# Two chained transformer blocks: four stage transitions reordered, the softmax's division and the recurrence's gate products issued later

### Which function is being tuned?

```python
def rmsnorm(x, g):
    x32 = x.astype(jnp.float32)
    y = x32 * lax.rsqrt(jnp.mean(x32 * x32, axis=-1, keepdims=True) + EPS)
    return (y * g.astype(jnp.float32)).astype(x.dtype)

def first_block(...):
        h = rmsnorm(x, norm_attn[l])
        ...                                   # three kinds of attention, 32 heads
        x = x + jnp.concatenate([o_a, o_b, o_c], axis=-1) @ w_out[l]
        h = rmsnorm(x, norm_mlp[l])
        x = x + conv_ffn(h, w_up[l], conv_w[l], conv_b[l], w_down[l])   # D_FF = 5632
    return rmsnorm(x, norm_final)

def rglru_branch(...):
    xc = lax.conv_general_dilated(x_r, ...) + conv_b
    xb = xc.reshape(B, S, RNN_BLOCKS, RNN_BLOCK_DIM)
    r = jax.nn.sigmoid(jnp.einsum('bshi,hij->bshj', xb, w_rg_a) + b_rg_a).reshape(B, S, C)
    i = jax.nn.sigmoid(jnp.einsum('bshi,hij->bshj', xb, w_rg_x) + b_rg_x).reshape(B, S, C)
    log_a = -LRU_C * r.astype(jnp.float32) * jax.nn.softplus(-lru_lambda.astype(jnp.float32))
    a = jnp.exp(log_a)
    mult = jnp.sqrt(-jnp.expm1(2.0 * log_a))
    ...
    b = mult * (i * xc).astype(jnp.float32)
    ...                                       # h_t = a_t h_(t-1) + b_t along the sequence
    y = h.astype(x_r.dtype) * jax.nn.gelu(y_r)
    return y @ w_rnn_o

def second_block(...):
        n = rms_norm(h, attn_norm[l])
        ...
        y_attn = mla_branch(...)              # 16 heads of softmax attention
        y_rnn = rglru_branch(...)
        h = h + (g_attn * y_attn + g_rnn * y_rnn) @ w_out[l]
        h = h + peer_ffn(...)                 # scores of 16384 experts, top 16 of each of 8 heads
        gate = jax.nn.sigmoid(rms_norm(h, ple_norm[l]) @ w_ple_gate[l])
        h = h + gate * (p[l] @ w_ple_proj[l])
    return rms_norm(h, final_norm)
```

### What does the change do?

At the start, the sixteen tiles of x are all raised (high and low halves) before any of them is squared, and pieces 2 and 3 are split after the first and the second four squares. In `weave`, the sum and the division of a softmax become a step of their own, `shares`, issued after the next job's front, and the second attention stage goes from lag 1 to lag 2. The hidden tiles of the feed-forward block, 44 in all, are taken as 4, 8, 8, 8, 8, 8 instead of 8, 8, 8, 8, 8, 4. In `recurrent`, the two gate products of a tile are issued two pieces later than before, and the steps after them (`rec2`, `rec3`) at three and four pieces, for one tile at a time instead of two. The load of p and the making of its halves go from the end of the expert-score stage to its start.

```diff
@@ -380,12 +380,12 @@
             raised(N1, k, xt[k])
         if c < 2:
             step("early", c, c)
-        for k in range(4 * c - 4, 4 * c):
-            if c:
-                squared(N1, k, xt[k])
-    for k in range(12, 16):
-        squared(N1, k, xt[k])
-    step("early", 3, 3)
+    low(N1)
+    for c in range(4):
+        for k in range(4 * c, 4 * c + 4):
+            squared(N1, k, xt[k])
+        if c < 2:
+            step("early", 3, 2 + c)
     ht = scale(N1, 4)["keys"]
     tq, tk, tv = [None] * 12, [None] * 12, {}
 
@@ -490,7 +490,7 @@
     def weave(jobs, front, back, fillers, lag=2):
         todo = [list(f) + [0, None][len(f) - 2:] for f in fillers]
         rounds, total = len(jobs) + lag + 1, sum(f[1] for f in todo)
-        now = [None]
+        now, behind = [None], []
 
         def advance(n, most, due):
             while most > 0 and (todo or now[0]):
@@ -511,10 +511,14 @@
                 back(jobs[n - lag - 1])
             if lag <= n < len(jobs) + lag:
                 transposed(jobs[n - lag])
+            if 0 < n <= len(jobs):
+                behind.append(jobs[n - 1])
             if n < len(jobs):
                 while any(f[3] is not None and f[3] <= n for f in todo + [now[0]] * (now[0] is not None)):
                     advance(n, 1, True)
                 front(jobs[n])
+            while behind:
+                step("shares", behind.pop(0))
             left = sum(f[1] for f in todo) + (now[0][1] if now[0] else 0)
             advance(n, left - total * (rounds - 1 - n) // rounds, False)
         while todo or now[0]:
@@ -583,7 +587,7 @@
         todo.append((to_k(D["w_in"], 22 + j, j, room), 2))
         if j % 2:
             todo.append((to_v(3 + j // 2, 128 * (j - 1), room), 4))
-    weave(jobs, front, back, todo, 1)
+    weave(jobs, front, back, todo, 2)
 
     step("mark", "h_read")
     h_free = [("P", "h_read"), ("V", "h_read")]
@@ -658,27 +662,25 @@
                 step("clear", n, zero, ("ff", n))
         later(1, joined)
 
-    def down(c, f, keys, N=None):
+    def down(c, first, f, keys, N=None):
         m = len(keys)
         flush()
         for n in range(16):
-            go(residual([D["w_down"][n, :, c * COLS:c * COLS + m * 128]], f.ap, keys, n))
+            go(residual([D["w_down"][n, :, 128 * first:128 * (first + m)]], f.ap, keys, n))
             if N and n:
                 prepare(N, n - 1, xt[n - 1])
         step("mark", f"down{c}")
         f.free = [("P", f"down{c}")]
 
-    before = None
+    before, first = None, 0
     for c in range(6):
         f, keys = FF.next(), []
-        ffree = list(f.free)
-        for k in range(8 if c < 5 else 4):
-            if k == 0:
-                ffree = list(f.free)
-            up(8 * c + k, f, k, keys, ffree)
+        ffree, m = list(f.free), 4 if c == 0 else 8
+        for k in range(m):
+            up(first + k, f, k, keys, ffree)
             if k == 1 and before:
                 down(*before)
-        before = (c, f, keys)
+        before, first = (c, first, f, keys), first + m
     flush()
     step("mark", "ups")
     N4 = prenorm("gfa", XT, 16, H, [("P", "ups")], twice=("norm_final", RT, [("V", "ups")]))
@@ -760,7 +762,7 @@
     kp_key = []
     go(roped(halved(D["w_kr"], 0), H, n4, kp, [], lambda i, key: kp_key.append(key), N4))
     step("lambda")
-    yt, pair = [None] * 16, []
+    yt = [None] * 16
     square = SQ.next()
     square_free = list(square.free)
     a2, square.free = square.ap, [("rec_w", 15)]
@@ -773,17 +775,16 @@
                         xc=sr.ap[0], u=sr.ap[2], ufree=sr_free, bfree=sr_free)
         yield from linT(halved(D["w_yr"], j), H, n4, "yr", j, norm=N4, made=lambda i, key: got.append(key),
                         u=sr.ap[3], ufree=sr_free, bfree=sr_free)
-        s = PP.next()
-        step("rec", j, sr.ap, rw.ap, got[0], got[1], s.ap, list(s.free), sr_free)
+        def gated():
+            s = PP.next()
+            step("rec", j, sr.ap, rw.ap, got[0], got[1], s.ap, list(s.free), sr_free)
+            s.free = [("rec_r", j)]
+        later(2, gated)
+        later(3, lambda: step("rec2", ((j, sr.ap),), a2, square_free))
+        later(4, lambda: step("rec3", ((j, sr.ap),)))
         rw.free = [("rg", j)]
-        s.free = [("rec_r", j)]
         yt[j] = ("y", j)
         sr.free = [yt[j]]
-        pair.append((j, sr.ap))
-        if j % 2 == 0 or j == 15:
-            later(1, lambda two=tuple(pair): step("rec2", two, a2, square_free))
-            later(2, lambda two=tuple(pair): step("rec3", two))
-            pair.clear()
 
     go(recurrent(0))
     go(recurrent(1))
@@ -923,6 +924,7 @@
     hsm = al(8)
     ppT = [al(S) for _ in range(2)]
     step("load_sk")
+    step("load_pp")
     tpq = [None] * 16
 
     def to_pq(n):
@@ -995,11 +997,9 @@
 
     go(to_pq(0))
     go(to_pq(1))
-    together([(to_pq(n), 2) for n in range(2, 16)] + [(scores_of(e), 2) for e in range(128)], heads_in(), 0.6)
-    step("load_pp")
     for k in range(2):
         step("halves", ("pp", k), PQ, k, ppT[k], [("pp_in",)])
-
+    together([(to_pq(n), 2) for n in range(2, 16)] + [(scores_of(e), 2) for e in range(128)], heads_in(), 0.6)
     GA = Ring([Slot([work[:, 2048 * i + 1024 * j:2048 * i + 1024 * j + 1024].rearrange("p (g t) -> p g t", t=S)
                      for j in range(2)], i) for i in range(3)])
     for b in GA.slots:
@@ -1964,12 +1964,16 @@
                 q.wait_ge(*V.now())
                 if len(parts) == 1:
                     e.tensor_scalar(c[:, 3:4], c[:, 0:1], -scale, None, ALU.mult).then_inc(*V.up(("mx", id_)))
-                    q.wait_ge(*done(("e", id_, 0)))
-                    e.reciprocal(c[:, 7:8], c[:, 4:5]).then_inc(*V.up())
                 else:
                     e.tensor_reduce(c[:, 3:4], c[:, 0:len(parts)], AX, ALU.max, negate=True
                                     ).then_inc(*V.up(("mx", id_)))
-                    q.wait_ge(*done(("e", id_, len(parts) - 1)))
+            elif k == "shares":
+                job = s[1]
+                parts, c, id_, nk = job["parts"], job["c"].ap, job["id"], (job["i"] + 1) * 128
+                q.wait_ge(*done(("e", id_, len(parts) - 1)))
+                if len(parts) == 1:
+                    e.reciprocal(c[:, 7:8], c[:, 4:5]).then_inc(*V.up())
+                else:
                     e.tensor_reduce(c[:, 7:8], c[:, 4:4 + len(parts)], AX, ALU.add).then_inc(*V.up())
                     q.wait_ge(*V.now())
                     e.reciprocal(c[:, 7:8], c[:, 7:8]).then_inc(*V.up())
```

### What does the profiler show before the change?

One profiled execution on the slowest core, in us unless ns is written; L12 is line 12 of the kernel. 1 busy time (PEld: TensorE's weight loads), 2 busy tenths in 40 slices (PEclk: granted clock), 3 DMA queues, 4 the chain that ended last, 5 costly groups with the idle time before them and its releaser, 6 DMA issues.

```text
span 4046.0 us, 66982 instructions
## 1 busy us (share of the span) xinstructions
PE 3886.3 (96%) x28202; PEld 3645.7 (90%) x28202; DVE 2491.1 (62%) x4328; ACT 1870.9 (46%) x2717; POOL 651.0 (16%) x474
## 2 busy tenths in 40 slices
PE   7999999999999899997999999999999999999998
PEld 6877889999999888887999999999999888888878
DVE  4465566666666666766555567777545455555566
ACT  3333355445444555555444445555444344444454
POOL 1000010000000300000000138888810000000011
PEclk8999999999999899998999999999999999999999
DMA  5523346666666444444665668888876677777754
GB/s 168 165 87 127 103 142 218 209 217 218 212 195 186 136 145 141 125 142 130 184 187 184 187 179 194 206 204 199 213 236 204 201 230 240 229 239 230 239 161 136
DMA packets 266348, 743.46 MB, mean 184 GB/s; under 512 B 60413, under 2 KB 87453, under 8 KB 265918
## 3 DMA queue, kind: packets, MB, share of 16 engines
q1 hardware_dynamic: 215358, 688.69, 54.6%
q0 software_dynamic: 50688, 50.49, 6.0%
HBM read 703.23 MB, written 35.83 MB: 183 GB/s over the span
## 4 chain that ended last, share of the span: by engine, by line
PE 89%; DVE 4%; ACT 4%; issue 1%; DMA 1%; POOL 1%; SPq 0%; DVEq 0%; ACTq 0%; POOLq 0%
PE ps L1255 64%; PE ps L1439 18%; PE ps L1264 2%; DVE spl L1809 2%; PE ps L1364 2%; ACT sph L1532 1%; PE ps L1392 1%; PE ps L1374 1%; POOL total L2174 0%; DVE t L1820 0%; ACT hcat L1543 0%; DVE t L2070 0%; DMA raw<-in_w_in 0%; ACT L1637 0%; DMA raw<-in_w_kdup 0%
## 5 line engine op out<-in xcount | busy, mean ns | idle before, releaser
L1255 PE MATMUL ps<-hcat,sph 128*128 128x256 f32 x11840 | 2174.9, 287 | 55.7 <-DVE spl L1809 13.1
L1532 ACT ACTIVATE sph<-raw 128x1024 fp32r<-128x1024 f32 (+1 forms) x1292 | 1331.2, 1033 | 1625.8 <-PE ps L1255 1170.6
L1809 DVE TENSOR_TENSOR spl<-raw,sph 128x1024 fp32r<-128x1024 f32 (+1 forms) x1292 | 1550.7, 1202 | 737.6 <-ACT sph L1532 734.7
L1255 PEld LDWEIGHTS ps<-hcat,sph 128*128 128x128 f32 x11840 | 1867.4, 194 | 75.4 <-issue 36.5
L1255 PE MATMUL ps<-hcat,spl 128*128 128x256 f32 x5920 | 1688.3, 285 | 0.0
L1255 PEld LDWEIGHTS ps<-hcat,spl 128*128 128x128 f32 x5920 | 1148.4, 194 | 0.0
L1439 PE MATMUL ps<-sph,t 128*128 128x512 f32 x2048 | 646.6, 397 | 9.5 <-DVE t L2145 9.5
L1255 PE MATMUL ps<-t,sph 128*128 128x256 f32 x3488 | 630.1, 283 | 16.0 <-DVE t L1746 10.8
L1255 PEld LDWEIGHTS ps<-t,sph 128*128 128x128 f32 x3488 | 541.1, 190 | 21.0 <-DVE t L1746 11.7
L2197 POOL DMA_INDIRECT gates_scratch<-t x256 | 477.4, 1865 | 124.1 <-issue 75.3
L1255 PE MATMUL ps<-t,spl 128*128 128x256 f32 x1744 | 493.6, 283 | 0.0
(11 more groups left out here) (244 smaller groups left out, 2262.4 us busy)
## 6 DMA issues: line engine op xcount, KB each, us to landing
raw<-in_u_dense SPq DMA_DIRECT2D x256, 512.0 KB, 4.7
raw<-in_peer_v SPq DMA_DIRECT2D x256, 512.0 KB, 4.6
raw<-in_w_up SPq DMA_DIRECT2D x176, 512.0 KB, 4.5
raw<-in_w_down SPq DMA_DIRECT2D x80, 512.0 KB, 4.3
raw<-in_w_in SPq DMA_DIRECT2D x52, 512.0 KB, 4.3
gates_scratch<-t POOLq DMA_DIRECT2D x32, 512.0 KB, 3.2
raw<-in_w_xr SPq DMA_DIRECT2D x32, 512.0 KB, 3.8
raw<-in_w_yr SPq DMA_DIRECT2D x32, 512.0 KB, 3.8
```

What stands on the lines that cost most here:

```text
L1255: ins = e.matmul(o, lhsT=a[c][:, j * 128:(j + 1) * 128], rhs=L["x"][d][:, n, :], start=k0 + j + c + d == 0, stop=k0 + j == last and c == 1)
L1532: e.activation(spl_ap[p["spl"]][0][:, 0:p["n"]], raw_ap[p["raw"]][:, 0:p["n"]], ACT.Copy).then_inc(*A.up(("hi", s[1])))
L1809: e.tensor_tensor(l[:, 0:p["n"]], raw_ap[p["raw"]][:, 0:p["n"]], h[:, 0:p["n"]].bitcast(fp32), ALU.subtract).then_inc(*V.up(("lo", s[1])))
```

### How long did it take before?

| | |
|---|---|
| median of 3 runs | 4053.97 us (4049.72 to 4054.42) |
| the profiled execution's own time | 4047.91 us |
| its span in the profile | 4046.0 us |
| TensorE matmul busy | 3886.3 us, 96% of the span |
| VectorE busy | 2491.1 us, 62% |
| ScalarE busy | 1870.9 us, 46% |
| GpSimd busy | 651.0 us, 16% |
| mean DMA traffic | 184 GB/s |

### What was expected?

TensorE bounds the kernel and the change removes none of its work, only idle time. Terms of 6, 4, 14, 12 and 6 us sum to 42: 4053.97 becomes 4012 us, range 3993 to 4038.

### Did it help?

About level: a run takes 0.31% less time than it did.

The changed kernel takes 4041.31 us (median of 9 runs, 4033.84 to 4043.71) against 4052.52 us before (9 runs): a ratio of 0.9969, 95% interval 0.9960 to 0.9978, so about 11 us are won where 42 were forecast. The profiled executions have spans of 4046.0 and 4032.0 us, 14 us apart; that of the changed kernel was the fastest of its nine.

A forecast was written before the change was run, and what follows sets the result against it.

The forecast's parts named there:

- Entry: 0 to 50.6 us, 23 idle: first product needs only the sixteen halves of x, not the squares between; 6 us won.
- Second attention stage: Attention of 360 to 488 us, 12.1 idle: VectorE takes the next job instead of standing behind the exponential; 4 us won.
- Last down-projection: 1346.5 to 1400.6 us, 17.4 idle: with eight hidden tiles last, GpSimd hides behind 24 products per tile; 14 us won.
- Recurrence: 1530 to 1879 us, 39 idle: two pieces more slack and the later division take most of two waits; 12 us won.
- The way to the other side: Recurrence: seven extra square-root groups and later chains hold up splits and scratch slots; 53 us lost, about 4065; slower: 0.05.
- Expert values: Their start, 3180 to 3190 us, 0.45 of 10 busy: p loaded a stage earlier leaves first gates' multiply and split; 6 us.

### Why was the prediction wrong?

The main cause of the outcome is the recurrence, where the gate products go two pieces of weights later and the square roots go one tile at a time instead of two. It was counted as a gain of 12 us and is a loss of 14 to 17: with this part alone undone, the kernel took 4024.24 instead of 4041.31 us. The stretch that holds the recurrence, from the end of the feed-forward block to the 3840 products behind the attention, took 478.39 us before, 493.21 with the change and 478.74 with this part undone. The other parts together win about 27 us, where 30 were forecast for them, so it is this one term that carried the time over the upper bound of 4038 us. That the 27 came so near 30 is partly luck: two of the terms fell 8 us short together, and 4 us came behind the start of the expert values, where no term stood.

Inside the recurrence there are two costs, and they don't add up. "Early" below is the place that the gate products had before, right behind a tile's second projection, and "late" the changed one.

- **The place of a tile's chain.** Late, its small steps on ScalarE and VectorE (tanh, exponential, square root, scan) stand ahead of the read-outs of the rotary and the key projection from PSUM, the memory in which TensorE's products land. The value projection, which needs two of three PSUM slots at once, then waits for 30.3 us, where it was 2.4. With seven square roots replaced by tanh, so that fourteen table loads were gone, these waits stayed as they were and the stretch took 494.2 us. Against the same single chains issued early, also with tanh, the late place costs 11.5 us of the stretch (482.7) and 10.5 of the whole time (4039.17 against 4028.65). Early, the gate products wait instead (29.1 us, late 9.9), and only 2.6 of the 11.5 us are idle time of TensorE; in the other 8.9 the same products took longer, 431.0 instead of 422.1 us, at a granted clock of 0.93 instead of 0.96. Why the clock was lower isn't shown. A fourth PSUM slot for projections took 10.1 us off the stretch with the chains late, and 5.0 with them early and in pairs; off the whole time it took 13.3 and nothing. So at least half of what it gave is the late order's own.
- **The table loads.** One tile at a time makes sixteen groups of square roots out of nine, and ScalarE loads its function tables 32 times in this part instead of 18. With the chains early and in pairs, seven square roots of a 128x1 tile that nothing reads, 14 more loads and nothing else, took the stretch from 478.7 to 493.1 us and the whole from 4024.24 to 4040.69.

Either the loads, with early chains, or the late place, with single chains and no more loads than before, brings the stretch to 493 to 495 us, and so do both together. The reason is in ScalarE's waits. Late, ScalarE had to wait for VectorE behind 27 of the 32 loads, at the square roots in 15 tiles of 16, so a load fills time in which it would stand idle: with fourteen loads gone, its idle time in the stretch rose by 18.9 us, about the 18.0 that they had taken. Early and one tile at a time, it waited behind 5 of 32, and its idle time rose by only 6.3 us when the loads were gone, while the stretch became 11.9 us shorter.

The Trainium skill, page "ScalarE: Activation LUTs", section "Table sets: the hidden batching unit", has the rule that was broken: calls should be batched by table set, and an exponential followed by a square root needs a switch. The trace agrees on that, with the 18 and 32 loads. Section "What ACT_TABLE_LOAD costs" of the same page puts a load at about 1283 ns and a switch with its drain at 2.66 us; the loads here take 1283 ns each. Where the page adds a drain, the trace shows none around a load, and the measurement decides: in the changed kernel one began 0.02 us after the activation before it and the next activation 0.02 us after it.

Term by term:

- *Entry, 6 us, as the products need only the halves of x:* right. The first long run of products started at 96.78 instead of 103.64 us, 6.9 sooner. In nine more traces with the same entry it started between 96.0 and 100.5 us, so the gain is 3 to 8 us, by the execution.
- *Second attention stage, 4 us, as VectorE no longer stands behind the exponential:* nothing measured. The step that failed is that VectorE's standing there held TensorE up. What TensorE waited for most, in both traces, is the score products' single PSUM slot (7.3 us in 16 waits before and after); no wait of TensorE there names the division. Putting the division back was tried only in the later attention stage, beside the recurrence: it brought VectorE's waits for the exponential back (24.1 us), and the time stayed the same (0.9968 of the time before, against 0.9969).
- *Last down-projection, 14 us, as GpSimd's sums hide behind twice the products:* the mechanism was right, the size wrong: 9.9 for the whole feed-forward block. TensorE's wait for GpSimd's last sum fell from 10.7 to 5.1 us and the idle time from 17.4 to 7.0. Nearly all of what is left is that wait and one of 1.8 us in the statistics behind the last tile.
- *Recurrence, 12 us, as two pieces of slack and the later division take most of the waits:* failed, as told. Half of the reading was right: the gate products' wait of 19.6 us for an unseen release is gone. Up to the second tile's gate products, ahead of the projections for the heads, this gave 10 us: the same weight products took 88.8 us before and 79.0 after. With those projections and the attention the rest went from 391.0 to 415.2 us. The later division won nothing: it was still there when the recurrence's part was undone, and the stretch took 478.74 us against 478.39. The step that failed was to count the removed waits as gained without asking what the moved steps would now stand in front of; and the extra square-root groups, named as a cost, were put into the 12 without a figure. The prediction also set waits read from 1400 us on, 19.6 and 13.1, against the 39 us idle from 1530 on; 13.8 and 8.7 us of them lie there.
- *The way to the other side* named the seven extra groups and the later chains, and priced them at 53 us, by the longest gate wait for each. The groups were at work, but at 14 us with early chains; with late ones, taking seven of them away gave nothing back that shows. The later chains were seen as holding up ScalarE's splits and the scratch tiles; that they stand ahead of the projections' read-outs, and so hold PSUM slots, wasn't named.
- *Expert values, 6 us, as p is loaded a stage earlier:* right; 7.3 us measured at their start, and up to 2.5 more in the products behind it, whose 3072 took 717.07 instead of 719.52 us (717.07 to 718.62 in the nine other traces).

### What carries over to other kernels?

Where every engine runs through its steps in the order of one list, a delayed step doesn't disappear: look up which read-outs it stands in front of at its new place, and which buffers these hold. A wait in the profile is worth what TensorE would do in its stead, and in a weave with three PSUM slots the next wait stands close behind. Count ScalarE's table switches when a loop over tiles is regrouped, also where ScalarE is busy for only half of the time: here 14 loads cost 14 us where ScalarE didn't wait behind them, and nothing that shows where it did.

### What did the runs show of the hardware?

ScalarE's share of busy time did not tell what table loads cost: in the stretch it was busy for 248 of 479 us with the recurrence undone, and for 268 of 493 us with the idle square roots. Its 14 more loads of 1283 ns make 18.0 of the 19.6 us between them, and the stretch became 14.4 us longer. In the changed kernel, where ScalarE waited for VectorE behind 27 of 32 loads, taking 14 loads away left the stretch as it was (493.21 and 494.24 us). One load in the changed kernel's chain (start, length, what; L1637 without a tile is the load):

```profile
1872.84 0.60 ACT t L1632
1873.46 1.28 ACT L1637
1874.76 0.42 ACT t L1637
```

The load begins 0.02 us after the exponential ends and the square root 0.02 us after the load.

The granted clock differed between executions of the same instructions. In the entry it was 0.83 over 50.6 us before and 0.96 over 45.5 us after the change; in nine more traces with the changed entry it was 0.89 to 0.96 over the same 45.5 us. In the 10 us in front of the expert values it was 0.76, and 1.00 in the 2.7 us that are left of them; the 3072 products that follow were 2.45 us shorter.
